# Squares in a scrap place, sums of lengths side by side, and gate groups moved behind the gated unit in a two-layer trunk

**Trace summary.** One profiled execution on the slowest core, in us unless ns is written; L12 is line 12 of the kernel. 1 busy time (PEld: TensorE's weight loads), 2 busy tenths in 40 slices (PEclk: granted clock), 3 DMA queues, 4 the chain that ended last, 5 costly groups with the idle time before them and its releaser, 6 DMA issues.

```text
span 1554.0 us, 24200 instructions; the slowest of 8 cores (1536.2 to 1554.0 us)
## 1 busy us (share of the span) xinstructions
PE 1390.0 (89%) x7568; PEld 642.4 (41%) x7568; DVE 852.5 (55%) x1163; ACT 749.0 (48%) x1303; POOL 705.4 (45%) x575
## 2 busy tenths in 40 slices
PE   4799898999999998889998989999787899998697
PEld 2344343333444443334343445554233445553243
DVE  2566484332324647677856937651478827542643
ACT  3534646776443364577665631234555521244433
POOL 0164033644554602349955435451734525543636
PEclk9999998999999999999989999999989999999899
DMA  8723105332882230311137597883159596963147
GB/s 211 135 40 70 28 1 91 113 96 92 275 226 37 30 49 5 62 21 62 62 103 236 192 183 194 188 187 101 20 115 318 215 226 176 206 136 72 27 143 264
DMA packets 141611, 194.39 MB, mean 125 GB/s; under 512 B 29120, under 2 KB 104656, under 8 KB 141392
## 3 DMA queue, kind: packets, MB, share of 16 engines
q1 hardware_dynamic: 94272, 157.29, 33.8%
q0 software_dynamic: 47216, 35.56, 15.9%
HBM read 163.35 MB, written 48.23 MB: 136 GB/s over the span
## 4 chain that ended last, share of the span: by engine, by line
PE 67%; DVE 9%; ACT 8%; issue 7%; DMA 5%; POOL 2%; SPq 1%; DVEq 0%; ACTq 0%; POOLq 0%
PE psd L1050 9%; PE psd L1704 6%; PE psf L1704 6%; PE psf L1050 5%; PE psd L1813 5%; PE psd L1260 4%; PE psd L1195 4%; PE psd L1224 3%; DVE Y L600 3%; PE psf L1217 3%; PE psd L1203 2%; PE psd L1749 2%; PE psd L1048 2%; PE psd L326 2%; PE psd L1799 2%
## 5 line engine op out<-in xcount | busy, mean ns | idle before, releaser
L1050 PE MATMUL psd<-hT,wr 128*128 128x512 bf16 x848 | 198.3, 379 | 2.2 <-ACT Y L1348 2.2
L1427 ACT ACTIVATE R<-psd 128x1024 bf16<-128x1024 f32 (+3 forms) x160 | 142.8, 897 | 83.9 <-PE psd L1203 83.0
L1704 PE MATMUL psd<-hT,wr 128*128 128x512 bf16 x512 | 123.0, 384 | 3.8 <-ACT Vt L336 1.9
L1050 PEld LDWEIGHTS psd<-hT,wr 128*128 128x128 bf16 x848 | 82.6, 98 | 100.8 <-issue 3.3
L1704 PE MATMUL psf<-hT,wr 128*128 128x512 bf16 x512 | 120.9, 379 | 1.8 <-DVE gbT L1931 1.7
L408 POOL TENSOR_TENSOR Y<-Y 128x1024 f32<-128x1024 f32 x32 | 76.8, 2401 | 92.6 <-DVE Y L402 83.3
L928 POOL TENSOR_TENSOR qkT<-Y 32x512 bf16<-32x512 f32 x64 | 80.5, 1258 | 77.8 <-DVE Y L516 77.7
L388 ACT ACTIVATE qkT<-psd 128x1024 bf16<-128x1024 f32 x64 | 65.5, 1024 | 96.0 <-PE psd L1813 52.3
L1050 PE MATMUL psf<-hT,wr 128*128 128x512 bf16 x432 | 103.4, 383 | 0.0
L408 POOL TENSOR_TENSOR qkT<-qkT 128x1024 f32<-128x1024 f32 x32 | 75.1, 2347 | 60.0 <-DVE qkT L402 59.9
L1224 PE MATMUL psd<-R,Vt 128*64 128x512 bf16 (+3 forms) x640 | 93.9, 367 | 1.5 <-DVE Y L774 0.4
(11 more groups left out here) (232 smaller groups left out, 2867.5 us busy)
## 6 DMA issues: line engine op xcount, KB each, us to landing
out<-Y SPq DMA_DIRECT2D x32, 512.0 KB, 3.4
out<-qkT SPq DMA_DIRECT2D x32, 512.0 KB, 3.3
Y<-x SPq DMA_DIRECT2D x26, 512.0 KB, 4.8
wr<-e_w_in POOLq DMA_DIRECT2D x12, 1024.0 KB, 10.4
xb<-x SPq DMA_DIRECT2D x22, 512.0 KB, 4.1
Y<-blob_scratch SPq DMA_DIRECT2D x32, 320.0 KB, 5.2
qkT<-x SPq DMA_DIRECT2D x16, 512.0 KB, 4.6
R<-tab_scratch SPq DMA_DIRECT2D x32, 256.0 KB, 6.4
```

The lines of the kernel that those rows point to most:

```text
L1050: ins = e.matmul(psf[4 + n % 3][:], lhsT=w[:, k, m * 128:(m + 1) * 128], rhs=hT[:, k, c * 512:(c + 1) * 512], start=(k == 0), stop=(k == 7))
L1427: e.activation(out=PT[n % 3][:, :, off:512], in_=psd[n % 2][:, :].rearrange("p (a q) -> p a q", a=2)[:, :, off:512], func=AF.Exp, scale=sc ...
L1704: ins = e.matmul(bank[:], lhsT=w[:, k, m * 128:(m + 1) * 128], rhs=hT[:, k, c * 512:(c + 1) * 512], start=(k == 0), stop=(k == 7))
```

**Starting point.**

| what | value |
|---|---|
| time, median of 3 runs | 1560.96 us (1554.96 to 1564.63) |
| profiled execution, its own time | 1555.57 us |
| span of its slowest core | 1554.0 us |
| TensorE busy | 1390.0 us, 89% |
| VectorE, ScalarE, GpSimd busy | 852.5, 749.0, 705.4 us |
| one centring on GpSimd (L1636, 128x512) | 1265 ns |
| one SiLU of the normalised tile on ScalarE (L1911) | 800 ns |
| one SiLU of a gate group of layer 0 (L1317), one square of two heads (L1328) | 0.60 us, 1.05 us |
| one load of a ScalarE function table | 1283 ns |

**Computes.**

```python
for i in range(2):                       # x: (16, 2048, 1024) float32
    h = rms_norm(x, pre_norm_g[i])
    y = even_mixer(h, ...) if i == 0 else odd_mixer(h, ...)
    x = x + rms_norm(y, post_norm_g[i])

def even_mixer(h, ...):                  # layer 0
    q, k, v, ga, pu, gb = split(h @ w_in)
    att  = moba_attention(rope(q), rope(k), v) * silu(ga)   # blocks of 256 keys, top 3 and the own one
    pool = multiscale_pool(pu) * silu(gb)
    return concat(att, pool) @ w_out

def odd_mixer(h, ...):                   # layer 1
    su, gc, ca, cb, gd = split(h @ w_in)
    y = s5_ssm(su)                                        # complex diagonal recurrence
    ya, yb = split(y @ glu_w + glu_b)
    ssm_out  = ya * sigmoid(yb) * silu(gc)
    c = causal_conv31(ca * sigmoid(cb))
    n = (c - mean(c)) * rsqrt(var(c) + EPS) * ln_g + ln_b
    conv_out = (silu(n) @ pw) * silu(gd)
    return concat(ssm_out, conv_out) @ w_out
```

**Change tried.** The squares of the first norm of the first sequence go to a scrap place (`junk`), so they no longer wait for a transpose; VectorE's scaling waits for it instead. The lengths are summed by four matmuls with 32 output columns each, placed side by side in the array by `tile_position`; the matrix `onesm` and its load are gone. The last four gate groups of layer 1 (s = 30, 31) move behind the GLU on TensorE, and their evictions into the SiLUs on ScalarE. The logarithm and exponential for the deviations are taken in two halves, at the 4th and the 10th GLU group. The centred tiles have ten places instead of eight, and the load of `wo0` is issued behind the 14th centring. The setup steps are placed at other attention items.

```diff
-            s0 = (20, 36, 50, 65)
+            s0 = (17, 32, 46, 60)
...
                     e.wait_ge(n_rt, o + 1)
+                    if call == 0 and tt >= 2:
+                        e.wait_ge(n_tr, tt - 1)
                     e.scalar_tensor_tensor(out=hb[tt % 2], in0=xs[i], ...).then_inc(n_hb, 1)
...
-                e.dma_start(out=onesm, in_=cd["onesm"][:, :, :]).then_inc(a_cp, 16)
...
                     for h in range(4):
-                        ins = e.matmul(psf[0][:], lhsT=onesm[:, h, :], rhs=sqt[h // 2][:, h % 2, :], start=(h == 0), stop=(h == 3))
+                        ins = e.matmul(psf[0][32 * h:32 * h + 32, :], lhsT=onesb[:, 0:32], rhs=sqt[h // 2][:, h % 2, :], start=True, stop=True, tile_position=(0, 32 * h))
...
-                    if o >= 2:
+                    if call:
                         e.wait_ge(n_tr, o - 1)
-                    e.activation(out=hb[tt % 2], in_=xs[i], func=AF.Square, accum_out=nst[:, c0:c0 + 1]).then_inc(n_sq, 1)
+                    e.activation(out=hb[tt % 2] if call else junk, in_=xs[i], func=AF.Square, accum_out=nst[:, c0:c0 + 1]).then_inc(n_sq, 1)
...
-                    if n == 3:
+                    if n == 0:
...
-                    elif n == 4:
+                    elif n == 1:
...
-                    elif n == 8:
+                    elif n == 6:
...
-            NU = 8
-            u1 = [...for i in range(4)] + [t.rearrange("p r k -> p (r k)") for t in tab]
+            NU = 10
+            u1 = [...for i in range(4)] + [t.rearrange("p r k -> p (r k)") for t in tab + R]
...
-                    e.wait_ge(l_mm, mm + 80)
-                    loadl1(e, "wo0", b)
                     def center(n):
...
                     for n in range(NU, 16):
                         center(n)
+                        if n == NU + 3:
+                            e.wait_ge(l_mm, mm + 80)
+                            loadl1(e, "wo0", b)
...
+                    if s == 30:
+                        e.wait_ge(s_sg, 16 * b + 15 + j)
...
                         e.wait_ge(c_mean, 4 * b + 3 + n)
-                        e.wait_ge(l_gt, 32 * (b + 1))
+                        e.wait_ge(l_gt, 32 * b + 28)
...
-                        slot_group(b, s, 0)
+                        if s < 30:
+                            slot_group(b, s, 0)
...
                     for n in range(16):
                         glu(b, n)
+
+                    for s in (30, 31):
+                        slot_group(b, s, 0)
+                        slot_group(b, s, 1)
...
-                        evict(b, s)
+                        if s < 30:
+                            evict(b, s)
...
-                        if n == 4:
+                        if n in (3, 9):
+                            hf = n // 9
                             e.wait_ge(c_dv, 8 * (b + 1))
-                            e.activation(out=m2, in_=m2, func=AF.Ln, bias=EPS).then_inc(c_rs, 1)
-                            e.wait_ge(c_rs, 2 * b + 1)
-                            e.activation(out=m2, in_=m2, func=AF.Exp, scale=-0.5).then_inc(c_rs, 1)
+                            v = m2[:, 2 * hf:2 * hf + 2, :]
+                            e.activation(out=v, in_=v, func=AF.Ln, bias=EPS).then_inc(c_rs, 1)
+                            e.wait_ge(c_rs, 4 * b + 2 * hf + 1)
+                            e.activation(out=v, in_=v, func=AF.Exp, scale=-0.5).then_inc(c_rs, 1)
...
                         c, ct = n // 4, n % 4
+                        if n in (1, 3):
+                            evict(b, 30 + n // 2)
                         e.wait_ge(c_u, 16 * b + n + 1)
...
-                        if n == 5:
-                            e.wait_ge(c_rs, 2 * (b + 1))
                         if 5 <= n < 5 + NU:
                             normalise(n - 5)
                     for n in range(NU, 16):
                         normalise(n)
-                        if n >= 10:
-                            gate(b, n - 10)
-                    for n in range(6, 16):
+                        if n >= NU + 1:
+                            gate(b, n - NU - 1)
+                    for n in range(15 - NU, 16):
                         gate(b, n)
```

More of the change, by code:

```diff
@@ L31, in host_consts @@
     esel = np.zeros((128, 8, 128), np.float32)
-    onesm = np.zeros((128, 4, 128), np.float32)
     for h in range(4):
-        onesm[:, h, 32 * h:32 * h + 8] = 1.0
         for n in range(8):
@@ L37, in host_consts @@
     c["esel"] = esel
-    c["onesm"] = onesm
     p32 = np.zeros((128, 128), np.float32)
@@ L421, in layer0 @@
             selall, stab = r8.f("selall", 8, 4, 32), r8.f("stab", 1024)
-            onesm, poolw = r8.bf("onesm", 4, 128), r8.bf("poolw", 4, 128)
+            poolw = r8.bf("poolw", 4, 128)
             gm, top8 = r8.f("gm", 4, 8, 8), r8.f("top8", 4, 8, 8)
@@ L1131, in project @@
                             if b == 0:
-                                e.wait_ge(a_cp, 80)
+                                e.wait_ge(a_cp, 64)
                         elif q % 2 == 0:
@@ L1486, in layer1 @@
             c2 = gu[:, 0:8192].rearrange("p (c t) -> p c t", c=4)
-            NU = 8
-            u1 = [gu[:, i * 1024:(i + 1) * 1024].bitcast(F32) for i in range(4)] + [t.rearrange("p r k -> p (r k)") for t in tab]
+            NU = 10
+            u1 = [gu[:, i * 1024:(i + 1) * 1024].bitcast(F32) for i in range(4)] + [t.rearrange("p r k -> p (r k)") for t in tab + R]
             sgf = [gu[:, i * 1024:(i + 1) * 1024].bitcast(F32) for i in (4, 5)]
@@ L1820, in _ @@
                             V(b, vs.index(s))
-                        slot_group(b, s, 0)
+                        if s < 30:
+                            slot_group(b, s, 0)
                         if s in cs:
                             convolve(b, cs.index(s))
-                        slot_group(b, s, 1)
+                        if s < 30:
+                            slot_group(b, s, 1)
                         if s in ys:
@@ L1986, in normalise @@
                         e.wait_ge(c_lv, 16 * b + n + 1)
+                        e.wait_ge(c_rs, 4 * b + 2 + 2 * (n // 8))
                         e.tensor_tensor(out=u1[n % NU], in0=u1[n % NU], in1=m2[:, n // 4, :], op=ALU.mult).then_inc(c_u, 1)
```

**After the run.** The kernel now needs 1.2% less time.

The changed kernel takes 1541.0 us in the median, against 1561.0 before: a ratio of 0.988 (95% interval 0.9855 to 0.991), which applied to the time before is 18.6 us less. Some executions run slow, at a lower granted clock on one die or both (one of five on either side here, 1670.2 and 1748.0 us); these two medians count them, and every other number in this document leaves them out. The profiled execution took 1538.1 us, with a span of 1536.6 us on its slowest core; the median of the eight cores' spans fell from 1547.2 to 1529.7 us.

A forecast was written before the change was run, and what follows sets the result against it. TensorE, busy for 89% of the span, was taken to bound the kernel. Gains of 8 (opening), 8 (sums of lengths), 10 (gated unit, pointwise product) and 1 (setup), less 2, gave 1561 - 25 = 1536 us, between 1520 and 1553.

The forecast's parts named there:

- less 2: Whole kernel: 2 us taken off the 27 us sum of gains, for waits given back.
- The sums of lengths, 8 us: Gate groups: four matmuls of 32 columns overlap, 0.25 to 0.45 us instead of 0.86; 0.4 to 0.6 saved, 16 times.
- The opening, 8 us: Opening: TensorE waits 16.4 us for copies out of the transposes; squares freed from waiting for a transpose save 8 us.
- writing to a scrap place lets ScalarE run ahead: Opening: the square of tile t no longer waits for the transpose of tile t-2, whose buffer it overwrote; 8 us expected.
- The gated unit and the pointwise product, 10 us: Both batches: four gate groups, about 7 us, fill the hole between these two stages; 5 us gained per batch.
- 2.5 us and two table loads: Gated unit, as costs: 2.5 us more centring ahead of the gate products, a second pair of table loads, 1.28 us each.
- The setup steps, 1 us: Setup steps: a gain of 1 us, stated without further detail.
- The way to the other side, 1563 us: Gated unit: late output weights and two more centrings lose 10 us per batch, ending at 1563 us; slower given 0.03.

**Why the prediction was right in its sum and wrong in three of its terms.**

The forecast was 1536 us (1520 to 1553), faster by 25 us, as a sum of 8 us in the opening, 8 in the sums of lengths, 10 around the gated unit and 1 from the setup steps, less 2. The kernel took 1541.0 us, 18.6 us less by the ratio of 0.988. **The main cause is two parts, the sums of lengths placed side by side (8.3 us in their stages) and the new places of the setup steps (7.7 us in theirs):** with only these two made, the kernel before came to a ratio of 0.9885 (0.986 to 0.991), the same as the whole change within some 4 us. The forecast had 9 us for the two.

- *The sums of lengths, 8 us: right, and for the reason given.* From the first of four 512-column matmuls to the next group it took 0.86 us before and 0.34 after, and the stage with eight such sums fell from 33.6 to 29.5 us, in both sequences: 8.3 us. The estimate was 0.25 to 0.45 us, from pairs with 64 columns that overlapped by two. ScalarE kept up, as it had to. The Trainium skill, "TensorEngine Tiling (Array Packing)", section Theoretical Speedup, gives up to four times for a dimension of 32 or less; this trace shows 2.5 times (0.86 to 0.34 us), with the next group's start included.

- *The opening, 8 us: nothing came, 55.8 us before and 56.1 after.* The step that failed: "writing to a scrap place lets ScalarE run ahead". It does not. ScalarE works in the order of its program, and there the square of x's tile t+2 stands behind the copy out of value group t-1, the product of tile t-1 with the value weights. TensorE turns tile t just before it starts value group t-1, so by the time that copy is done the removed wait has long been met. The trace of before said so: in the opening, squares wait for DMA alone (7.7 and 9.5 us), ScalarE's copies for TensorE (14.3 us). The timeline after shows the loop, which repeats every two tiles:

```profile
49.88 0.60 ACT L1307 ACTIVATE Vt<-psd 128x512 bf16<-128x512 f32 x1 [1.86 <-PE psd L1046]
...
50.37 1.05 ACT L1287 ACTIVATE qkT<-Y 128x1024 bf16<-128x1024 f32 x1
...
52.27 1.28 DVE L502 SCALAR_TENSOR_TENSOR hb<-Y,nst,gt 128x1024 bf16<-128x1024 f32 x1 [2.19 <-ACT nst L1291]
...
53.47 0.68 DVE L507 COPY hT<-psb 128x1024 bf16<-128x1024 bf16 x1
...
54.30 0.61 PE L1028 MATMUL psb<-identb,hb 128*128 128x128 bf16 x8 [1.75 <-DVE hT L507]
```

  The copy out (L1307) waits for the value group, the square (L1287) follows it, VectorE's scaling (L502) waits 2.19 us for the square's result, its next copy (L507) stands behind that, and TensorE waits 1.75 us for the copy. With the statistics put one tile further ahead in ScalarE's queue, and nothing else altered, the opening took 43.0 us: 13 us were there to be had in this stage, by the order of the queue. In the whole time, one run of that kernel took 1536.2 us, 4.8 under the changed kernel's median.

- *The gated unit and the pointwise product, 10 us: 5.5 us.* The mechanism was right, the size off. From the first statistics matmul to the output product the stretch fell from 85.9 to 82.8 and 83.5 us. The four gate groups fill the hole ahead of the pointwise product: on the slowest core TensorE's wait there fell from 5.2 to 1.5 us and its second wait, within that product, from 4.9 to 2.0, and the product from 23.2 to 17.8 and 17.3 us. But GLU grew by 5.2 and 5.6 us, where the prediction had seen 2.5 us and two table loads. The two more centrings on GpSimd made the longest wait of TensorE in GLU 5.7 us instead of 3.4; with eight places it was 3.4 again, and GLU 40.4 and 39.5 us, but the pointwise product grew to 19.7, so over the whole stretch the two more places gave nothing (84.3 and 82.7 us without them). The 2.5 us were read from a row that is no centring (L1636, 1265 ns, multiplies by a table of the recurrence); a centring took 1157 ns, two of them 2.3 us. The second logarithm and exponential, at the 10th group, bring a wait of 3.6 us of their own, which stays with eight places. On ScalarE that second break is:

```profile
1087.29 1.28 ACT L1914 ACT_TABLE_LOAD   x1
1088.59 1.06 ACT L1914 ACTIVATE qkT<-qkT 128x1024 f32<-128x1024 f32 x1
1089.74 1.06 ACT L1916 ACTIVATE qkT<-qkT 128x1024 f32<-128x1024 f32 x1
1090.81 1.28 ACT L1920 ACT_TABLE_LOAD   x1
1092.11 0.69 ACT L1920 ACTIVATE R<-psf,glub 128x512 f32<-128x512 f32 x1
```

  4.8 us from the first load to the next sigmoid, of which 2.56 are the two loads. That the split itself makes this wait is read from the trace; no run took the split back. The Trainium skill, "ScalarE: Activation LUTs", section What ACT_TABLE_LOAD costs, says 1283 ns for a load, and the trace agrees; it adds a drain of about 1380 ns, which isn't seen here, as the logarithm starts 1.30 us after the load did.

- *The setup steps, 1 us: 7.7 us.* The step that failed is this term's size: 1 us was put down for the new places without a reason. The steps stand in ScalarE's queue between the exponentials that TensorE waits for. In the kernel before, two of them fell together with the logarithm, the copies and the inverse at the end of a head pair, at item 64 of the 80 score tiles; TensorE waited 0.67 and 0.82 us there on every core, and on four of the eight it then ran at half its clock for some 10 us. The second sequence's attention, beside which the steps run, took 161.9 us before and 154.2 after, the first one, which has none, 138.5 in both. Of the 161.9 us 24.8 were at the lower clock, and of the 154.2 us 16.6; TensorE's idle time fell from 12.0 to 8.0 us. By an estimate from these numbers each makes up some 4 us of the gain. With the steps' four quarters put back to their old items (20, 36, 50 and 65), the stage took 162.6 us; with the last quarter alone (65 for 60), 156.3; with the three early steps alone (3, 4 and 8 for 0, 1 and 6), 157.6. So the quarters' old places alone bring the loss back, the early steps' a part of it, and no single quarter was shown to carry it. The three don't add up because of the clock: with the quarters back, cores of one kernel took 156.1 and 162.6 us, with granted clocks of 1.00 and 0.78 in the same 20 us.

- *The way to the other side, 1563 us (its own terms give 1564):* it did not come about. Of its two causes, the later load of the output weights delays nothing: from the last pointwise matmul to the first output matmul it is 1.3 us before and after. The other, two more centrings ahead of the gated unit, did come, but GLU lost 5.2 and 5.6 us and not 10, and the pointwise product gave as much back.

So two errors of about 7 and 8 us stood against each other, which was luck, and the gated unit brought half of its 10 us. The stages do not add up to the whole exactly: the listed ones give some 23 us, the slowest core 18.6. The long stretch from layer 1's output product of sequence 1 to the statistics of sequence 2 read 252.6 us before and 254.7 after, with cores from 249 to 260; that difference was not explained.

**What to carry to other kernels.**

Before a wait is credited with time, look for a row in which it came last: on an engine that works in the order of its program an earlier instruction may already wait for something that comes later, and then taking the wait away buys nothing, while moving the instruction ahead of that one does (13 us of a stage here). Small side work on an engine that feeds TensorE is to be placed away from that engine's own crowded items, because a wait of under a microsecond can be followed by ten microseconds at half the clock, as on four of eight cores here. Sums over partitions that need few output rows can stand side by side in the array: four took 0.34 us instead of 0.86.

**What the runs showed of the hardware.**

- All eight cores of the kernel before had two TensorE waits of 0.67 and 0.82 us, some 3 us apart, at the same place of one stage, with the engine busy for the rest. On four of them the granted clock then stood at 0.50 for some 10 us, and pairs of score matmuls took 1.03 us instead of 0.60; on the other four it did not fall there.
- With the setup quarters put back, the same program on eight cores of one chip split into two groups, 156.1 to 157.5 us and 162.6 to 163.7 us for one stage, by whether the granted clock fell at that place.
- Four 512-column matmuls with 32 output columns each, placed side by side, took 0.34 us from their first start to the next group's, against 0.86 us for four with 128.
